# Expert weights and the norm-2 vector in 128-row blocks instead of interleaved rows

**Trace summary.** One profiled execution on the slowest core, in us unless ns is written; L12 is line 12 of the kernel. 1 busy time (PEld: TensorE's weight loads), 2 busy tenths in 40 slices (PEclk: granted clock), 3 DMA queues, 4 the chain that ended last, 5 costly groups with the idle time before them and its releaser, 6 DMA issues.

```text
span 1170.3 us, 13741 instructions
## 1 busy us (share of the span) xinstructions
PE 1091.4 (93%) x5463; PEld 543.3 (46%) x5463; DVE 367.3 (31%) x554; ACT 200.8 (17%) x289; POOL 118.3 (10%) x85
## 2 busy tenths in 40 slices
PE   6999988899999999999999999999999999998987
PEld 5999977643433333333333333333333333334342
DVE  5998995503021212121212121221212121212122
ACT  4537453301010101010101010101010101010101
POOL 3446566200000000000000000000000000000000
PEclk9999998899999999999999999999999999999998
DMA  9665559579999999999999999999999999999992
GB/s 270 222 211 180 168 193 386 235 298 422 426 427 428 428 427 427 430 427 430 428 428 428 428 428 429 430 427 430 428 429 429 428 428 430 427 430 428 427 424 91
DMA packets 56975, 441.48 MB, mean 377 GB/s; under 512 B 6384, under 2 KB 29036, under 8 KB 31788
## 3 DMA queue, kind: packets, MB, share of 16 engines
q1 hardware_dynamic: 53852, 436.80, 90.4%
q0 software_dynamic: 464, 3.69, 0.8%
q10 hardware_dynamic: 2624, 0.50, 0.3%
HBM read 439.90 MB, written 1.06 MB: 377 GB/s over the span
## 4 chain that ended last, share of the span: by engine, by line
PE 81%; DVE 13%; issue 2%; DMA 1%; ACT 1%; POOL 1%; DVEq 0%; POOLq 0%; SPq 0%; ACTq 0%
PE ps L1522 59%; PE ps L1515 6%; PE ps L1612 5%; DVE work L1207 2%; DVE work L1205 2%; PE ps L1394 2%; DVE work L1176 2%; DVE wlo L889 2%; PE ps L1574 2%; PE ps L1296 1%; PE ps L1289 1%; PE ps L1290 1%; PE ps L1429 1%; PE ps L1433 1%; PE ps L1430 1%
## 5 line engine op out<-in xcount | busy, mean ns | idle before, releaser
L1522 PE MATMUL ps<-ring,work 128*64 128x512 f32 x3056 | 690.2, 605 | 21.5 <-DVE work L1176 21.5
L1522 PEld LDWEIGHTS ps<-ring,work 128*64 128x64 f32 x3056 | 224.2, 140 | 442.5 <-issue 417.9
L1216 DVE TENSOR_TENSOR work<-work,ps 128x512 f32<-128x512 f32 x64 | 44.1, 689 | 279.0 <-PE ps L1612 279.0
L1176 DVE TENSOR_TENSOR work<-ps,n 128x256 f32<-128x256 f32 (+1 forms) x48 | 24.7, 514 | 302.8 <-PE ps L1515 302.8
L821 ACT ACTIVATE work<-work 128x512 f32<-128x512 f32 x32 | 20.2, 632 | 549.9 <-DVE work L1196 548.4
L549 POOL TENSOR_SCALAR small<-small 128x1 f32<-128x1 f32 x6 | 2.5, 421 | 940.9 <-ACT work L851 937.9
L1289 PE MATMUL ps<-xg_hi,whi 128*128 128x256 f32 x352 | 87.2, 286 | 0.5 <-ACT whi L672 0.5
L560 POOL TENSOR_TENSOR wlo<-work,whi 128x1024 fp32r<-128x1024 f32 x30 | 79.3, 2645 | 76.2 <-ACT whi L672 76.0
L1290 PE MATMUL ps<-xg_lo,whi 128*128 128x256 f32 x352 | 86.3, 283 | 0.0
L1515 PEld LDWEIGHTS ps<-work 128*128 128x128 f32 x520 | 65.7, 198 | 32.7 <-issue 32.7
L1515 PE MATMUL ps<-work 128*128 128x128 f32 x520 | 75.2, 293 | 0.7 <-DVE work L1168 0.7
(11 more groups left out here) (207 smaller groups left out, 637.1 us busy)
## 6 DMA issues: line engine op xcount, KB each, us to landing
ring<-in_w_gate_up SPq DMA_DIRECT2D x127, 2048.0 KB, 18.8
ring<-in_w_down SPq DMA_DIRECT2D x62, 2048.0 KB, 17.4
work<-in_w_in SPq DMA_DIRECT2D x22, 1024.0 KB, 5.4
work<-in_w_out SPq DMA_DIRECT2D x8, 1024.0 KB, 5.0
ring<-in_w_down SPq DMA_DIRECT2D x4, 1024.0 KB, 22.5
ring<-acum_scratch POOLq DMA_DIRECT2D x1, 2048.0 KB, 7.6
work<-in_w_gate_up SPq DMA_DIRECT2D x1, 2048.0 KB, 18.9
work<-in_x SPq DMA_DIRECT2D x2, 512.0 KB, 4.3
```

Of the source, the lines that this page charges most:

```text
L1176: dve.tensor_tensor(xsel[:, ks, :], ps[:, 4:6, :].rearrange("p b (k j) -> p (b k) j", j=P)[:, ks, :], spread(n2[:, ks], 2, P), ALU.mult)\
L1216: ins = dve.tensor_tensor(h[:, t, cols], h[:, t, cols], ps[:, ADD_BANKS[n], :], ALU.add)
L1522: mm = pe.matmul(ps[a * 64:a * 64 + 64, bank, :], lhs[:, a * 64:a * 64 + 64], w[a], start=first, stop=last, skip_group_check=True)
```

**Timings so far.**

| | before |
|---|---|
| median of 3 runs | 1170.79 us (1170.19 to 1172.01) |
| profiled execution, its time / its span | 1172.01 us / 1170.3 us |
| TensorE matmul busy | 1091.4 us (93%) |
| TensorE weight load busy | 543.3 us (46%) |
| VectorE / ScalarE / GpSimd busy | 367.3 / 200.8 / 118.3 us |
| moved by DMA, mean over the span | 441.48 MB, 377 GB/s |
| share of 16 DMA engines, SyncE's and ScalarE's loads of weights and activations (q1) | 90.4% |

**Computes.**

```python
# SEQ = 256 tokens, D_MODEL = 1024, N_EXPERTS = 32, TOP_K = 4, EXPERT_FF = 1024
def rms_norm(x, w):
    return x * lax.rsqrt(jnp.mean(x * x, axis=-1, keepdims=True) + EPS) * w

def moe_block(xf, w_router, b_router, w_gate_up, b_gate_up, w_down, b_down):
    logits = xf @ w_router + b_router
    top_logit, top_idx = lax.top_k(logits, TOP_K)
    gates = jax.nn.softmax(top_logit, axis=-1)
    # for each expert e, over the tokens that chose it (xb = their rows of xf):
    gu = xb @ w_gate_up[e] + b_gate_up[e]          # (1024 x 2048)
    gate, up = gu[:, :EXPERT_FF], gu[:, EXPERT_FF:]
    gate = jnp.minimum(gate, SWIGLU_LIMIT)
    up = jnp.clip(up, -SWIGLU_LIMIT, SWIGLU_LIMIT)
    hid = (up + 1.0) * (gate * jax.nn.sigmoid(SWIGLU_ALPHA * gate))
    out = hid @ w_down[e] + b_down[e]              # (1024 x 1024)
    # y[token] += out * gate weight of that token

def reference(x, ...):
    h = x + mixer_block(rms_norm(x, norm1_w), ...)  # SSD scan and short convolution, w_in, w_out
    h = h + moe_block(rms_norm(h, norm2_w), ...)
    return rms_norm(h, final_norm_w)
```

**Change tried.** A partition now holds, of each block of 128 rows, one row: row p of block k goes to partition p. Each chunk of `w_gate_up` is thus read as 2 runs of 8 KB per partition and each chunk of `w_down` as 4 runs of 4 KB, where both were one run of 16 KB. The last two chunks of `w_down`, loaded in halves, are split by rows instead of by the middle of each partition's run: 2 runs of 4 KB where there was one of 8 KB. TensorE reads contiguous columns of `x2`, `h` and `hid`. `norm2_w` is loaded as 8 more rows of the table that TensorE transposes into `chan` at the start, not by a load of its own, and `w_router` is loaded by blocks of 128 rows.

```diff
@@ -70,12 +70,8 @@
 R_SCW = R_CB + XT
 R_SN = R_SCW + SC_TAPS * KD
 R_SCN = R_SN + KD
-ROWS = R_SCN + KD
-
-
-def pick(first, n, step):
-
-    return slice(first, first + step * (n - 1) + 1, step)
+R_N2 = R_SCN + KD
+ROWS = R_N2 + KD
 def spread(ap, axis, n):
@@ -149,7 +145,6 @@
         ones = sb("ones", [P, P])
         iota = sb("iota", [P, T])
         chan = sb("chan", [P, ROWS])
-        n2 = sb("n2", [P, KD])
         small = sb("small", [P, 640])
         used = [0]
@@ -385,7 +380,7 @@
         CONSTS = 7
         GATHER_PARTS = (slice(0, 2), slice(2, 4), slice(4, KD))
         ADD_BANKS = (2, 3, 6, 7)
-        ROW_LOADS = 7
+        ROW_LOADS = 8
         LAST = A_BLOCKS + 4 * B_TURNS
         OUT_BLOCKS = 8
@@ -429,7 +424,8 @@
                                 (R_CB, ssd_conv_b.rearrange("(n p) -> n p", p=P)),
                                 (R_SCW, sc_conv_w.rearrange("w (n p) -> (w n) p", p=P)),
                                 (R_SN, ssd_norm_w.rearrange("(n p) -> n p", p=P)),
-                                (R_SCN, sc_norm_w.rearrange("(n p) -> n p", p=P))):
+                                (R_SCN, sc_norm_w.rearrange("(n p) -> n p", p=P)),
+                                (R_N2, norm2_w.rearrange("(n p) -> n p", p=P))):
                 sp.dma_start(rows[at_row:at_row + src.shape[0], :], src).then_inc(rows_loaded, 16)
             sp.dma_start(skip2[0:KD, :], d_skip.rearrange("(q a) -> q a", a=2)).then_inc(rows_loaded, 16)
             for b in range(A_BLOCKS):
@@ -464,11 +460,13 @@
                     dst, full = chunk0, chunk0_full
                 if step < 4:
                     src = w_gate_up[ds(e, 1), step * 256:step * 256 + 256, :]
-                    sp.dma_start(dst, src.rearrange("o (p k) n -> p (o k n)", p=P)).then_inc(full, 16)
+                    sp.dma_start(dst.rearrange("p (k n) -> p k n", k=2),
+                                 src.rearrange("o (k p) n -> p (o k) n", p=P)).then_inc(full, 16)
                 else:
                     step -= 4
                     src = w_down[ds(e, 1), step * 512:step * 512 + 512, :]
-                    sp.dma_start(dst, src.rearrange("o (p k) n -> p (o k n)", p=P)).then_inc(full, 16)
+                    sp.dma_start(dst.rearrange("p (k n) -> p k n", k=4),
+                                 src.rearrange("o (k p) n -> p (o k) n", p=P)).then_inc(full, 16)
             def load_pass(rnd, first):
                 done = rnd * (PAIRS * CHUNKS)
@@ -489,9 +487,9 @@
                     for c in range(2 * CHUNKS - 2, 2 * CHUNKS):
                         slot = (c - 1) % RING
                         sp.wait_ge(chunk_done, done + (t * 2 * CHUNKS + c - RING + 1))
-                        src = w_down[PAIRS * 2 - 2 + c % 2, 512:1024, :].rearrange("(p k) n -> p (k n)", p=P)
-                        sp.dma_start(ring[:, slot, half * 2048:half * 2048 + 2048],
-                                     src[:, half * 2048:half * 2048 + 2048])\
+                        src = w_down[PAIRS * 2 - 2 + c % 2, 512 + half * 256:512 + half * 256 + 256, :]
+                        sp.dma_start(ring[:, slot, half * 2048:half * 2048 + 2048].rearrange("p (k n) -> p k n", k=2),
+                                     src.rearrange("(k p) n -> p k n", p=P))\
                             .then_inc(ring_full[slot] if half else last_half, 16)
@@ -604,8 +602,9 @@
                 sc_squares(q)
             pool.tensor_tensor(sq_sc[:, 0:T], sq_sc[:, 0:T], sq_sc[:, T:2 * T], ALU.add).then_inc(sc_summed, 1)
-            pool.wait_ge(moe_params, 80)
-            pool.tensor_tensor(wr, wr, spread(n2[:, :], 2, E), ALU.mult).then_inc(wr_ready, 1)
+            pool.wait_ge(moe_params, 64)
+            pool.wait_ge(chan_ready, 1)
+            pool.tensor_tensor(wr, wr, spread(chan[:, R_N2:R_N2 + KD], 2, E), ALU.mult).then_inc(wr_ready, 1)
             for g in range(GROUPS):
                 pool.wait_ge(g_scaled, 8 * (g + 1))
@@ -694,10 +693,7 @@
                 act.activation(xg_hi[:, 4 * n:4 * n + 4, :], xnT[:, 4 * n:4 * n + 4, :], ACT.Copy)\
                     .then_inc(xhi_ready, 1)
             split_hi(1)
-            act.dma_start(wr.rearrange("p (s k) n -> p s (k n)", k=2),
-                          w_router.rearrange("(s p k) n -> p s (k n)", p=P, k=2)).then_inc(moe_params, 16)
-            act.dma_start(n2.rearrange("p (s k) -> p s k", k=2),
-                          norm2_w.rearrange("(s p k) -> p s k", p=P, k=2)).then_inc(moe_params, 16)
+            act.dma_start(wr, w_router.rearrange("(k p) n -> p k n", p=P)).then_inc(moe_params, 16)
             act.dma_start(br_row, b_router.partition_broadcast(P)).then_inc(moe_params, 16)
             for n in range(2):
                 act.dma_start(bdn[n * E:n * E + E, :], b_down).then_inc(moe_params, 16)
@@ -786,7 +782,7 @@
                 split_hi(b)
                 raw, parts_, cols = BIAS_PIECES[n]
                 if n == 0:
-                    act.wait_ge(moe_params, 80)
+                    act.wait_ge(moe_params, 64)
                 elif n == 2:
                     act.wait_ge(bgu_loaded, 32)
                 if n > 0:
@@ -1104,7 +1100,7 @@
             build_sele(0, 0)
-            dve.wait_ge(moe_params, 80)
+            dve.wait_ge(moe_params, 64)
             def copy_hT(n, m):
                 dve.wait_ge(hT_ps, 2 * n + m + 1)
                 dve.tensor_copy(hT[:, 1 - n, 4 * (1 - m):4 * (1 - m) + 4, :],
@@ -1175,7 +1171,7 @@
                 dve.wait_ge(gather_ps, tiles + (n + 1))
                 dve.tensor_tensor(xsel[:, ks, :],
                                   ps[:, 4:6, :].rearrange("p b (k j) -> p (b k) j", j=P)[:, ks, :],
-                                  spread(n2[:, ks], 2, P), ALU.mult)\
+                                  spread(chan[:, R_N2 + ks.start:R_N2 + ks.stop], 2, P), ALU.mult)\
                     .then_inc(xsel_ready, 1)
             def item(i, g, p, rnd):
@@ -1401,8 +1397,8 @@
                 t, half = 1 - n, 1 - m
                 pe.wait_ge(mix_taken, 8 + 2 * n + m + 1)
                 for k in range(4):
-                    mm = pe.transpose(ps[:, 4 + 2 * n + m, k * P:k * P + P],
-                                      h[:, t, pick(512 * half + 256 * (k // 2) + k % 2, P, 2)], ident[:, :])
+                    c = (4 * half + k) * P
+                    mm = pe.transpose(ps[:, 4 + 2 * n + m, k * P:k * P + P], h[:, t, c:c + P], ident[:, :])
                 mm.then_inc(hT_ps, 1)
             def logits(n, halves_):
@@ -1471,7 +1467,7 @@
             pe.wait_ge(ms_ready, 2)
             out_group(range(4, 6), xg_hi, xg_lo, 0, 4)
             pe.wait_ge(mix_taken, 4)
-            pe.wait_ge(moe_params, 80)
+            pe.wait_ge(moe_params, 64)
             pe.wait_ge(wr_ready, 1)
             last = [LAST + 6, LAST + 7]
@@ -1513,7 +1509,7 @@
                 for k in range(KD)[GATHER_PARTS[n]]:
                     for t in range(TT):
                         mm = pe.matmul(ps[:, 4 + k // 4, (k % 4) * P:(k % 4) * P + P],
-                                       x2[:, t, pick(256 * (k // 2) + k % 2, P, 2)], sel[:, t, :], start=(t == 0), stop=(t == TT - 1))
+                                       x2[:, t, k * P:k * P + P], sel[:, t, :], start=(t == 0), stop=(t == TT - 1))
                 mm.then_inc(gather_ps, 1)
             def halves(bank, lhs, w, first, last):
@@ -1571,7 +1567,8 @@
                 for n in range(2):
                     pe.wait_ge(hid_ready, i * 2 + (n + 1))
                     for f in range(4):
-                        mm = pe.transpose(ps[:, n, f * P:f * P + P], hid[:, pick(512 * n + f, P, 4)], ident[:, :])
+                        mm = pe.transpose(ps[:, n, f * P:f * P + P], hid[:, (4 * n + f) * P:(4 * n + f) * P + P],
+                                          ident[:, :])
                     mm.then_inc(hidT_ps, 1)
                 pe.wait_ge(selg_ready, i + 1)
                 for tt in range(TT):
```

**Forecast.** The prediction took TensorE to set the pace with DMA full and only 3 us ahead; 16 us more DMA time less 3 us of slack made 13 us longer, 1183 us, range 1169 to 1195.

**Effect.** The edit cost 1.7% of the run time.

| | before | after |
|---|---|---|
| median | 1171.4 us (1170.19 to 1172.68, 4 runs) | 1190.35 us (1188.11 to 1192.25, 4 runs) |
| ratio to before | | 1.0166, 95% interval 1.0147 to 1.0183 |
| span of the profiled execution | 1170.3 us | 1190.9 us |
| TensorE matmul busy | 1091.4 us | 1086.2 us |
| DMA packets of the whole execution | 56975 | 97678 |

The account below looks back on a forecast made before the run.

Parts of the forecast that it names:

- DMA has almost no reserve, so a lower rate reaches the end: Experts' part: DMA engines full at 428 GB/s, a chunk landing 3 us early, so nearly any rate loss reaches the end.
- The packets cost 16 us of DMA time: Expert weight loads: smaller packets take 640 us instead of 633 for w_gate_up, 326 instead of 317 for w_down.
- 3 us of slack come off: Weight loads at the experts' part: a chunk landed 3 us before use, so 16 us more DMA time lengthens the kernel 13 us.
- 0.65 to slower: Whole kernel: chance 0.65 that the change makes it slower, against 0.25 the same and 0.1 faster.
- Contiguous reads save TensorE 2 to 4 us, and the gain vanishes where DMA is the bound: TensorE's gathers and transposes: dropping strided reads saves perhaps 2 to 4 us, nothing where DMA bounds, since 403 MB must arrive.
- mostly paced by their columns: TensorE's gathers and transposes: column count mostly sets instruction time, so removing strided reads gains little, perhaps 2 to 4 us.
- The row load at the start delays `w_in` by under 0.5 us: Kernel start: the extra row load for norm2_w holds up the load of `w_in` by under 0.5 us.

**Why the kernel became slower and the prediction held.**

The main cause is the number of DMA packets. Weights arrive in packets of 8 and 4 KB where they arrived in 16 KB, and each further packet costs its engine about 9.5 ns. With old addresses, old strided reads and only the packets cut in the change's way, the kernel took 1189.78 us, against 1190.35 us for the change and 1171 us for before. An item is the work for two experts, 25.17 MB of weights, and there are 16 of them. The lengths of an item once TensorE waits for DMA lie on one line:

| what is loaded how | further packets per engine and item | item | ns per further packet |
|---|---|---|---|
| all in 16 KB (the change without its packets) | 0 | 58.72 us | |
| w_down in 4 KB, w_gate_up in 16 KB | 96 | 59.64 us | 9.6 |
| w_gate_up in 8 KB, w_down in 4 KB (the change, and the packets alone) | 160 | 60.24 us | 9.5 |
| all in 4 KB | 288 | 61.44 us | 9.4 |

The Trainium skill ("DMA: Bandwidth & Descriptors", Bandwidth, Measured) puts the floor of a 4 KB transfer issued from GpSimd, 64 packets at the least, at about 10.5 ns per packet. That figure divides the time of a whole small transfer by all its packets; the 9.4 to 9.6 ns here come on top for each packet of one engine, in loads of 2 MB issued from SyncE with 16 engines at work. So the two are not the same quantity, and no run here tests the skill's.

Point by point:

- **DMA has almost no reserve, so a lower rate reaches the end: right.** Before, TensorE took 58.04 us per item. DMA would have taken 58.72, the length measured once it set the pace with 16 KB packets, so over 15 items it fell 10 us behind and ended 3 us ahead of need. The slack at the start was thus some 13 us, an estimate. The loads of w_gate_up in the trace of before show the same. From issue to landing they took, between 300 and 400 us (first line) and between 1072 and 1100 us (second line):

```profile
DMA to landing us min/median/max: 10.4/14.7/19.0
DMA to landing us min/median/max: 20.1/24.2/28.5
```

  The change loses 60.24 - 57.92 = 2.3 us of the slack per item, which lasts not quite six items; TensorE's first wait for a weight comes at 627.7 us, in the seventh. From the eighth on each item takes 60.24 us.
- **The packets cost 16 us of DMA time: right in mechanism, too small.** Measured are 16 x (60.24 - 58.72) = 24 us. The term that failed is the time of the old packets. The forecast divided their rate by the DMA share, 428/1.01 = 424 GB/s, and so took 950 us for all of them; but 25.17 MB in 58.72 us are 428.6 GB/s, the rate as the row gave it, and 16 x 58.72 = 940 us. A share above 1 was no capacity left over. The total forecast for the new packets, 640 + 326 = 966 us, was close to the 16 x 60.24 = 964 us measured, but with some luck in its two parts. The 419 GB/s taken for 8 KB packets came from a window of 10 us, which held

```profile
DMA packets 439, 4.19 MB, mean 419 GB/s; under 512 B 49, under 2 KB 49, under 8 KB 49
```

  That is 390 packets of 8 KB or more, where 4.19 MB in 8 KB alone are some 510: about 120 of them had 16 KB. By the items, 8 KB packets move 422 GB/s (16.78 MB of w_gate_up in 60.24 us less the 20.48 us that 8.39 MB take in 4 KB packets). The rate for 4 KB packets came from 2 us of 205 packets, 420 GB/s at share 1.02; divided by the share it gave 412, and 410 was measured (25.17 MB in 61.44 us). So the same scaling hit there and missed for the old packets. With 940 for 950 the sum gives 26 us less 3 of slack, 23 us and 1194 us.
- **3 us of slack come off: right.** 24 us less 3 leave 21 us, of which 20 us show between the ends of the first and the last item (890.6 us after, 870.8 us before), and 19 us in the median. The forecast of 1183 us was 7 us low and inside its range of 1169 to 1195 us. It gave 0.65 to slower without saying where slower begins: that fits if any loss clear of noise counts, while by a line at 2% both its own 1183 us (1.0% over) and the measured 1.66% would be the same.
- **Contiguous reads save TensorE 2 to 4 us, and the gain vanishes where DMA is the bound: the second half right, the size not measured by any run.** The change without its packets took 1168.12 us, 2.8 us less than before. But the 2.8 us are not what TensorE saved. Its items took 57.92 us instead of 58.04, then three took 56.22 us at a higher granted clock, and then DMA set 58.72 us per item. The gain ended where DMA's 3 us of slack were used up. That it lies between 2 and 4 us is partly luck. In the changed kernel items were 0.12 us shorter while TensorE set the pace, 0.7 us in all for six items.
- **Why shorter reads gave only 0.12 us per item: the clock took back most of it.** From the first transpose of `hid` to the first product of the down steps it took 2.93 us before (732.46 to 735.39) and 2.25 us after (558.48 to 560.73). But the 64 products of the two down steps, contiguous in both kernels, became longer. Here they are of before, of after, and of the change without its packets in the stretch at clock 1.00:

```profile
735.39 14.88 PE L1522 MATMUL ps<-ring,work 128*64 128x512 f32 x64
560.73 15.65 PE L1518 MATMUL ps<-ring,work 128*64 128x512 f32 x64
618.93 13.95 PE L1516 MATMUL ps<-ring,work 128*64 128x512 f32 x64
```

  The granted clock fell in each of these items of before and after (window, its length, busy of PE, PEld, DVE, ACT, POOL; clock, DMA share, GB/s), first two of before, then three of after:

```profile
733.90:734.80 0.90, 0.89 (x4) 0.89 (x5) 0.43 (x2) 0.00 (x0) 0.00 (x0) 0.50 0.94 401
736.40:737.40 1.00, 1.00 (x6) 0.35 (x4) 0.00 (x0) 0.00 (x0) 0.00 (x0) 0.55 1.00 426
559.90:560.70 0.80, 0.78 (x6) 0.64 (x6) 0.43 (x2) 0.08 (x1) 0.00 (x0) 1.00 1.01 404
561.70:562.70 1.00, 1.00 (x4) 0.24 (x2) 0.00 (x0) 0.00 (x0) 0.00 (x0) 0.50 1.01 401
563.70:564.70 1.00, 1.00 (x6) 0.32 (x4) 0.00 (x0) 0.00 (x0) 0.00 (x0) 0.62 1.08 434
```

  A clock of 0.50 is the lower of TensorE's two levels, 1.2 of 2.4 GHz. Before, it lasted from the second group of four transposes into the down steps. After, those transposes still ran at 1.00 and the fall came later, onto the down steps, which took 0.77 us longer. The whole 1.70 us between items of 57.92 and 56.22 us is that between down steps of 15.65 and 13.95 us. Just before the fall TensorE had waited twice for VectorE, 0.89 and 0.70 us before, 0.89 and 0.79 us after; the items without a fall have such waits too, so these alone do not decide it, and no run tells what does.
- **TensorE's instructions "mostly paced by their columns": it holds for the matmuls of these transposes at one clock, not for their weight loads.** Before and after, the transposes of `hid` (engine, instruction, count, shortest/median/longest ns), and third the kernel with all weights in 4 KB packets, which reads with the stride of before, from 700 to 1100 us at a clock of 1.00:

```profile
L1574 PEld LDWEIGHTS ps<-ident,work x128: 195/213/230, 267.8 to 1140.9; 128*128 128x128 f32 x128
L1574 PE MATMUL ps<-ident,work x128: 283/386/489, 267.8 to 1141.1; 128*128 128x128 f32 x128
```

```profile
L1570 PEld LDWEIGHTS ps<-ident,work x128: 137/140/231, 268.9 to 1162.9; 128*128 128x128 f32 x128
L1570 PE MATMUL ps<-ident,work x128: 272/273/476, 268.9 to 1163.0; 128*128 128x128 f32 x128
```

```profile
L1577 PEld LDWEIGHTS ps<-ident,work x48: 195/210/220, 744.7 to 1053.7; 128*128 128x128 f32 x48
L1577 PE MATMUL ps<-ident,work x48: 283/284/387, 744.7 to 1053.8; 128*128 128x128 f32 x48
```

  At the same clock a read 4 elements apart costs the median matmul 11 ns (284 against 273) and its weight load 70 (210 against 140). The 386 ns of before, and most of the 8 us by which these matmuls' sum on the page fell (29.8 to 21.9 us), are the lower clock in half of them. By the Trainium skill ("SBUF — State Buffer", Door 1: The DMA port swizzle, the note on cachelines), accesses to the same line of 16 bytes are at full speed and each one that crosses into a new line pays; four float32 apart is exactly that case, and the slower weight load agrees. But the transposes of `h` went from 2 elements apart, which is two reads to a line, to contiguous, and their median weight load fell as much, from 209 to 140 ns. A line shared by two reads did not make the stride free here.
- **The row load at the start delays `w_in` by under 0.5 us: too small to see, and a pair of traces misleads here.** The first products that read `w_in`, 16 for dt, started at 14.77 us after and at 14.74 before. They took 5.35 us after and 3.61 before, and the experts' part started about 1 us later. But with the start untouched and only the packets cut they took 5.55 us, so this is not the change's.

**What to carry to other kernels.**

Where DMA engines are full, count packets as well as bytes: layouts that cut a partition's run from 16 KB to 8 or 4 KB cost 1.6 to 4.6% of DMA time here, although 4 KB is a large packet. When TensorE sets the pace and the share of DMA is 1, compare landing times early and late in the stream; times that grow show that DMA is the slower of the two and that the ring is using up its lead, so a kernel that "never waits for a load" may be 3 us from doing so. To price a new packet size, set long stretches of like packets against each other, check in the packet counts that they are alike, and do not divide a rate by a share above 1: here 10 us were a mix, and 2 us gave 420 GB/s where 410 was kept up. When an instruction seems to have become faster, compare it at the same granted clock before calling it the instruction's own gain.

**What the runs showed of the hardware that was not expected.**

- The cost of a packet is linear from 0 to 288 further packets (9.4 to 9.6 ns each), and it is the same whether neighbouring partitions or the same partition read neighbouring rows (items of 60.24 us in both).
- The DMA share exceeds 1 and rises with the packets (1.01, 1.02, 1.03) while the rate falls (429, 418, 410 GB/s). It tells of busy engines, not of work done.
- In the kernel with contiguous reads and 16 KB packets the mean granted clock was 0.97 at first (items of 57.92 us), then 1.00 with nothing changed in the work (items of 56.22 us). At 1.00 TensorE's items were 2.5 us shorter than DMA's 58.72. What kept the clock from falling was not tried.
- Shorter transposes moved the fall of the clock onto the down steps, which then took 15.65 instead of 14.88 us: a saving of 0.68 us in one place came out as a loss of 0.77 us in the next.
